# Reordered loads, copies and a bank release in an FFN, two mixers, gated merge, FFN layer

**Profiler page.** One profiled execution on the slowest core, in us unless ns is written; L12 is line 12 of the kernel. 1 busy time (PEld: TensorE's weight loads), 2 busy tenths in 40 slices (PEclk: granted clock), 3 DMA queues, 4 the chain that ended last, 5 costly groups with the idle time before them and its releaser, 6 DMA issues.

```text
span 2086.8 us, 26480 instructions
## 1 busy us (share of the span) xinstructions
PE 2033.2 (97%) x9404; PEld 1650.6 (79%) x9404; DVE 1402.8 (67%) x2333; ACT 789.5 (38%) x1479; POOL 183.5 (9%) x160
## 2 busy tenths in 40 slices
PE   7999999999999999999998999999999999999996
PEld 5878888888887777777776888887788888888884
DVE  4977666666988455566886443458876676666976
ACT  6343333234455243443545112134333333334453
POOL 4000000000022000142440000012000000000012
PEclk9999999999999999999999999999999999999998
DMA  5223323257535111001113111123233233266433
GB/s 177 81 93 110 106 104 103 90 191 255 162 126 201 37 41 41 31 31 41 46 46 152 41 51 50 51 81 117 82 116 106 95 107 106 92 216 242 142 100 108
DMA packets 83868, 217.41 MB, mean 104 GB/s; under 512 B 9179, under 2 KB 9215, under 8 KB 81824
## 3 DMA queue, kind: packets, MB, share of 16 engines
q1 hardware_dynamic: 69568, 164.66, 23.3%
q10 hardware_dynamic: 12544, 46.16, 6.2%
q0 software_dynamic: 1632, 4.98, 0.7%
HBM read 160.68 MB, written 55.08 MB: 103 GB/s over the span
## 4 chain that ended last, share of the span: by engine, by line
PE 89%; DVE 6%; ACT 2%; issue 1%; POOL 1%; DMA 1%; DVEq 0%; SPq 0%; ACTq 0%; POOLq 0%
PE bank L1915 19%; PE bank L1917 19%; PE bank L1916 19%; PE bank L1871 9%; PE bank L1873 9%; PE bank L1872 9%; PE bank L2066 1%; PE bank L2103 1%; PE bank L2079 1%; POOL acc L779 1%; PE bank L2135 0%; DMA h<-xT 0%; PE bank L2116 0%; DVE op_l L1336 0%; DVE sp L1695 0%
## 5 line engine op out<-in xcount | busy, mean ns | idle before, releaser
L1915 PE MATMUL bank<-B_h,op_h 128*128 128x512 f32 x624 | 247.3, 396 | 14.1 <-DVE op_l L1336 9.0
L1871 PE MATMUL bank<-xh,wh 128*128 128x512 f32 x640 | 257.1, 402 | 0.0
L1915 PE MATMUL bank<-T_h,op_h 128*128 128x512 f32 x640 | 249.8, 390 | 1.9 <-ACT rstd L921 1.1
L1872 PE MATMUL bank<-xl,wh 128*128 128x512 f32 x640 | 250.4, 391 | 0.0
L1873 PE MATMUL bank<-xh,wl 128*128 128x512 f32 x640 | 250.2, 391 | 0.0
L1916 PE MATMUL bank<-T_l,op_h 128*128 128x512 f32 x640 | 249.4, 390 | 0.0
L1917 PE MATMUL bank<-T_h,op_l 128*128 128x512 f32 x640 | 249.3, 390 | 0.0
L1917 PE MATMUL bank<-B_h,op_l 128*128 128x512 f32 x624 | 244.9, 392 | 0.0
L1916 PE MATMUL bank<-B_l,op_h 128*128 128x512 f32 x624 | 244.7, 392 | 0.0
L1915 PE MATMUL bank<-gs_h,op_h 128*128 128x512 f32 x616 | 240.9, 391 | 0.7 <-DVE gs_l L1370 0.7
L1916 PE MATMUL bank<-gs_l,op_h 128*128 128x512 f32 x616 | 240.0, 390 | 0.0
(11 more groups left out here) (197 smaller groups left out, 3517.7 us busy)
## 6 DMA issues: line engine op xcount, KB each, us to landing
gr<-g_ops SPq DMA_DIRECT2D x154, 256.0 KB, 2.7
raw<-stream SPq DMA_DIRECT2D x56, 512.0 KB, 3.5
gate<-ffn_in SPq DMA_DIRECT2D x44, 512.0 KB, 4.0
up<-ffn_in SPq DMA_DIRECT2D x44, 512.0 KB, 4.9
g_ops<-tT SPq DMA_DIRECT2D x78, 256.0 KB, 2.0
g_ops<-gb SPq DMA_DIRECT2D x58, 256.0 KB, 5.0
A<-ffn_down ACTq DMA_DIRECT2D x6, 1536.0 KB, 7.5
h_spill<-h ACTq DMA_DIRECT2D x32, 256.0 KB, 2.2
```

The source lines that it names most:

```text
L1871: nc.tensor.matmul(out, wh[slot][:, cols], hi, start=first, stop=False)
L1872: nc.tensor.matmul(out, wh[slot][:, cols], lo, start=False, stop=False)
L1915: nc.tensor.matmul(out, op_h[slot][:, cols], hi, start=first, stop=False, skip_group_check=True)
```

**Timings so far.**

| | value |
|---|---|
| median of 3 runs | 2087.05 us (2086.81 to 2088.5) |
| the profiled execution's own time | 2088.57 us |
| its span in the profile | 2086.8 us |
| TensorE (PE) busy | 2033.2 us, 97% of the span |
| VectorE (DVE) busy | 1402.8 us, 67% |
| ScalarE (ACT) busy | 789.5 us, 38% |
| GpSimd (POOL) busy | 183.5 us, 9% |
| mean granted TensorE clock | 0.992 of full speed |

**Reference program.**

```python
def swiglu(x, w_gate, w_up, w_down):
    return (jax.nn.silu(x @ w_gate) * (x @ w_up)) @ w_down

def hybrid_layer(...):
    h = x + 0.5 * swiglu(rms_norm(x, ffn1_norm), ffn1_w_gate, ffn1_w_up, ffn1_w_down)   # D_FF = 2816
    u = rms_norm(h, mix_norm)
    aq, ak, av, bq, bk, bv, ga, gb = split(u @ w_in + b_in)
    ya = dilated_attention(aq, ak, av, rel_bias)            # mixer A, 12 heads, 3 dilations
    yb = sliding_window_sink_attention(bq, bk, bv, sinks, rel_bias)   # mixer B, 8 heads, window 128
    merged = sigmoid(ga) * (ya @ w_branch_a) + sigmoid(gb) * (yb @ w_branch_b)
    h = h + merged @ w_out
    h = h + 0.5 * swiglu(rms_norm(h, ffn2_norm), ffn2_w_gate, ffn2_w_up, ffn2_w_down)
    return h
# the result is rms_norm(h, final_norm)
```

**Modification.** In the first merge step the gate tiles of the fourth pair get a buffer of their own and are asked for before the third pair's; the residual's return is issued by ScalarE only after the sigmoids of the second pair, in two halves with a semaphore each. In mixer B's chunks ScalarE copies both transposed banks and VectorE none. In each FFN the last plain gate bank is read by VectorE in step 31 and no more in 32, the matching up bank in step 33 (as a step number, 31 + 2) where it was 33 (32 + 1); the silu stays at 32, and the low part of B11's second half goes from step 32 to 31.

```diff
-E_TIME = (7, 13, 15, 19, 24, 27, 31, 32)
+E_TIME = (7, 13, 15, 19, 24, 27, 31, 31)
...
-    z_in = [... ((112, 196), (140, 142), (112, 114), (140, 142)))]
+    z_in = [... ((112, 196), (140, 142), (112, 114), (214, 216)))]
...
 # GpSimd
-            for t in range(4):
+            for t in (0, 1, 3, 2):
                 pool.wait_ge(gz_out[t], 32)
                 if t == 1:
                     pool.wait_ge(t_done, 2 * (CHUNKS - 2) + 2)
                 elif t == 2:
                     pool.wait_ge(pv_out, CHUNKS)
                     pool.wait_ge(mul_done, 5)
                 elif t == 3:
-                    pool.wait_ge(mul_done, 10)
+                    pool.wait_ge(job_out, 2 * PROJ)
...
 # ScalarE
-                            if j == E_TIME[2 * p + h_]:
+                            if j == E_TIME[2 * p + h_] + (p == PLAIN - 1 and h_):
                                 plain_silu(f, p, h_)
...
                     act.wait_ge(t_done, 2 * c + 2)
+                    if c >= 4 * A_UNITS:
+                        dst, src = transposed(c, 0)
+                        nc.scalar.activation(dst, src, ACT.Copy).then_inc(t_out[0], 1)
                     dst, src = transposed(c, 1)
                     nc.scalar.activation(dst, src, ACT.Copy).then_inc(t_out[1], 1)
...
+                        if t == 1:
+                            for n in range(2):
+                                back = slice(n * HALF, (n + 1) * HALF)
+                                act.dma_start(h[:, :, back], h_spill[:, :, back]).then_inc(h_back[n], 16)
                         act.wait_ge(mul_done, 5 * job + 5)
...
             act.wait_ge(spilled, 16 * 16)
-            act.dma_start(h[:], h_spill[:, :, :]).then_inc(h_back, 16)
             merge_step(0)
...
 # VectorE
-                        if j == E_TIME[c] + (c == 2 * PLAIN - 1):
+                        if j == E_TIME[c] + 2 * (c == 2 * PLAIN - 1):
                             scaled_up(f, c // 2, c % 2)
...
-                      (29, "T4", 0), (30, "T4", 1), (31, "B11", 0), (32, "B11", 1), (33, "B21", 0), (34, "B21", 1),
+                      (29, "T4", 0), (30, "T4", 1), (31, "B11", 0), (31, "B11", 1), (33, "B21", 0), (34, "B21", 1),
...
-                if e[0] == "exp":
+                if e[0] == "exp" or e[0] == "t" and e[1] >= 4 * A_UNITS:
                     continue
...
-                elif e[0] == "t":
+                elif e[0] == "t" and e[1] < 4 * A_UNITS:
...
-                if isinstance(i, int) and i == 0:
-                    dve.wait_ge(h_back, 16)
                 for d in range(16):
                     hf, k = d // 8, d % 8
+                    if k == 0 and isinstance(i, int) and i == 0:
+                        dve.wait_ge(h_back[hf], 16)
```

More of the change, by code:

```diff
@@ L412, in build @@
     stage = [place(f"stage{s}", [P, HALF], at(20 + 2 * s)) for s in range(2)]
-    z_in = [[place(f"z_in{t}{g}", [P, HALF], at(k)) for g, k in enumerate(ks)] for t, ks in enumerate(((112, 196), (140, 142), (112, 114), (140, 142)))]
+    z_in = [[place(f"z_in{t}{g}", [P, HALF], at(k)) for g, k in enumerate(ks)] for t, ks in enumerate(((112, 196), (140, 142), (112, 114), (214, 216)))]
     bias_B = place("bias_B", [P, B_HEADS, 2 * P], at(104))
@@ L492, in build @@
         flip_made = sem("flip_made")
-        h_back = sem("h_back")
+        h_back = [sem("h_back0"), sem("h_back1")]
         stored = sem("stored")
```

**Predicted.** TensorE was taken to bound the kernel, busy 97% of the span. The terms 4.5 (merge) + 4 (FFNs) + 2.5 (mixer B) make 11 us, less 1 us for new small waits: 2077 us, range 2069 to 2084.

**Outcome.**

| | before | after |
|---|---|---|
| median of 10 runs | 2088.01 us | 2082.27 us |
| lowest to highest | 2086.74 to 2089.66 | 2081.31 to 2083.02 |
| span of the profiled execution | 2086.8 us | 2080.4 us |

The account below looks back on a forecast made before the run.

Parts of the forecast that it names:

- The merge, forecast at 4.5 us: First merge step: residual issued later, third pair's gate tiles land in about 4 us; gains 2.5 us wait, 2 us clock.
- The FFNs, forecast at 3 us and 1 us of clock: Each FFN: TensorE's 1.9 us wait for the last gate bank goes, gaining 1.5 us per FFN, plus 1 us of clock.
- The clock term: FFN stretch with granted clock of 0.89: 1 us of gain counted for the clock.
- Mixer B, forecast at 2.5 us: Mixer B: of VectorE's 16 removed copies only those just ahead of TensorE's waits count, 2.5 us, hardly any clock loss.
- ScalarE has room, and the residual is back in time: Mixer B and merge: ScalarE has room for the copies; otherwise delayed exponentials and late residual, near 2096 us, slower chance 0.03.

**Why the prediction was right in its direction, and which step of it failed.**

The main cause of the 6 us is that VectorE now stands less in TensorE's way in two places. The new times of the FFNs' last gate bank alone make the kernel 2084.78 us, against 2087.98 before (ratio 0.9977); moving mixer B's copies of bank 4 from VectorE to ScalarE alone makes it 2084.34 us (0.9980). The merge part alone (gate tiles asked for in another order, the residual's return later in ScalarE's program) gives nothing (2089.28 us, 1.0004). Forecast was 2077 us with a range of 2069 to 2084; measured 2082.27. The forecast gain of 10 us was too large by some 4 us, and one step carries that. The range held the time by its width and not by foresight: without the 4.5 us of the merge the prediction's own terms give 4 + 2.5 - 1 = 5.5 us of gain, and 5.7 were measured, but the prediction did not foresee that the merge could bring nothing.

- *The merge, forecast at 4.5 us: this step failed.* The forecast was that with the residual issued later the third pair's gate tiles land in about 4 us, so that TensorE's wait shrinks by 2.5 us and 2 us of lost clock come back. They took 8.02 us, against 7.56 before, and the wait grew from 3.6 to 4.4 us. The residual's transfers stand behind two sigmoids in the program but were issued at 1128.58 us, before the first of them ran (1129.11), and 0.67 us before GpSimd's loads (1129.25). With the change as it is, but the residual's transfers made to wait until those tiles had landed, the load took 2.95 us, TensorE's wait fell from 4.4 to 1.0 us, the granted clock in the 5 us behind it was 1.00 in place of 0.67, and the kernel ran in 2075.26 us. From the end of the mixers to the first residual addition that kernel took 20.8 us, where three traces with the merge of before took 25.2 to 26.2: 4.3 to 5.3 us less. (By the medians it is 7.0 us faster than the full change; 1.7 us of the difference between the two traces lie at the very end of the kernel, where the edit changes nothing.) So the size of that step was sound, and its premise, that later in the program is later on the queues, was not.
- *The FFNs, forecast at 3 us and 1 us of clock: about right in sum, 3.5 us by the trace of that part alone.* VectorE reads the bank 3.75 us sooner in the first FFN, the wait of 1.9 us went in each, and a wait of 0.9 to 1.0 us on the next sum came. The clock term was not there as forecast. The granted clock of 0.89 over 103 to 118 us is a property of that one execution: with only the copies moved or only the merge changed, both with the same 1.9 us wait, the same window shows 1.00, and the sum behind it begins at 119.13 and 118.89 us, no sooner than the 118.87 of the kernel before.
- *Mixer B, forecast at 2.5 us: 3.1 us by the trace of that part alone, 2.7 in the full change.* The waits on scaled probabilities fell from 6.1 to 3.4 us, as forecast in kind. The clock loss there stayed, as forecast: the two windows from 1035 to 1080 us had 0.88 and 0.95 before, 0.81 and 0.98 after.
- *ScalarE has room, and the residual is back in time: right.* ScalarE's busy time rose from 789.5 to 795.8 us, and no new TensorE wait on it appeared. Even with the residual issued at 1133.29 us no addition is seen to wait for it, though its first half landed at about 1144.0 us and was added from 1144.05.

The parts add up: by the medians 3.2 + 3.6 - 1.3 = 5.5 us, where the full change brings 5.7.

**What to carry to other kernels.**

To put a large transfer behind a small one, give it a wait on the small one's landing; a place further down the issuing engine's program, behind compute, did not do it here. Two streams released by one semaphore race, and here the 4 MB one won by 0.67 us. When work is moved from one engine to another, count only what stands ahead of one of TensorE's waits: 16 copies of about 0.6 us, over 9 us together, brought 3 us here. Before a lower clock in a window is counted as a gain, see whether it is there in a second trace with the same wait.

**What the runs showed of the hardware.**

- A transfer on ScalarE's queue was issued 0.53 and 1.14 us before the starts of the two activations that precede it in the program.
- Two loads of 256 KB each from GpSimd's queue landed 2.95 us after the second's issue without the residual's transfer, and 8.02 us beside this 4 MB, issued within 1.3 us of its start. With the residual issued 5.4 us ahead of them they took 7.56 us.
- The clock's drop near the first gate bank's wait moves between executions: with that wait of 1.9 us in place, 103 to 118 us had a granted clock of 0.89 in one trace and 1.00 in two others. Behind the pause of 4.4 us in the merge it was 0.67 over 5 us, and behind one of 1.0 us it stayed at 1.00.
- The same wait of 2.7 us at the end of the kernel was followed by 4.6 us up to the next activation in four traces and by 2.9 us in two, so traces of two kernels differ by up to 1.7 us where the kernels do not.
